# Reciprocal roots on GpSimd, substitution's merge products on VectorE, and a projection slot inside retention

### What does this kernel compute?

```python
def rmsnorm(x, g):
    x32 = x.astype(F32)
    y = x32 * lax.rsqrt(jnp.mean(x32 * x32, axis=-1, keepdims=True) + EPS)
    return (y * g.astype(F32)).astype(x.dtype)

def merge_branches(h, ys, w_branch, w_merge, w_out):
    m = jax.nn.sigmoid(h @ w_merge[0]) * (ys[0] @ w_branch[0])
    for n in range(1, N_BRANCHES):
        m = m + jax.nn.sigmoid(h @ w_merge[n]) * (ys[n] @ w_branch[n])
    return m @ w_out

def hybrid_layer(...):
    h = modulate(rmsnorm(x, p['g_pre_mix']), sh, sc)         # first norm
    y = token_mixer(h, ...)   # one projection, then retention (ret), HGRN2 (hg), attention (at), gated DeltaNet (gd), merged
    x = x + gt * rmsnorm(y, p['g_post_mix'])                 # middle norms: this one
    f = ec_moe(modulate(rmsnorm(x, p['g_pre_ffn']), shf, scf), ...)   # and this one; 16 experts
    x = x + gtf * rmsnorm(f, p['g_post_ffn'])                # output norm
```

### Which lines change?

Three things. (1) In the substitution VectorE itself multiplies three of the merge products, ahead of fixed steps: 0, 11 and 22 in layer 0, 0, 9 and 20 in layer 1; GpSimd keeps the others and all adds to memory. (2) The reciprocal roots of the first norm, the middle norms and the output norm leave ScalarE: its squares are scaled by 1/sqrt(D) and summed, and GpSimd adds epsilon and raises to -0.5, one column at a time, tile by tile. VectorE then waits for its own tile's root, the two squares of the output projection's halves each wait for their half alone, and output stores are issued between the roots. (3) The third projection slot of hg (256 columns, 6 jobs in layer 0 and 4 in layer 1) moves from ahead of retention into it: a job after each of the first tiles, the last but one ahead of the inter-chunk products (beside the scan), the last one ahead of the turning of y (beside the head norm). Retention's state products move from bank 7 to the upper half of bank 6. `proj_pe` and `proj_act` are split, without other change, so that one job (`proj_job_pe`, `proj_job_act`) can be called alone.

```diff
+            if c == mod_beside(L, "hg", 2):
+                return regA[:, 7168:7680], 7, 7
...
-                ins = nc.scalar.activation(XN(i), XF(i), ACT.Square, accum_out=stat[:, i:i + 1])
-            achain(ins)
-            achain(nc.scalar.activation(stat[:, 8:8 + NT], stat[:, 0:NT], ACT.Ln, bias=eps_col, scale=1.0 / D))
-            nc.scalar.activation(stat[:, 16:16 + NT], stat[:, 8:8 + NT], ACT.Exp, scale=-0.5).then_inc(sem("rstd"), 1)
+                nc.scalar.activation(XN(i), XF(i), ACT.Square, scale=D ** -0.5, accum_out=stat[:, i:i + 1]).then_inc(sem("squared"), 1)
...
+        def rsqrt_pool(out, mean):
+
+            pchain(nc.gpsimd.tensor_tensor(out, mean, eps_col.to_broadcast([P, out.shape[1]]), ALU.add))
+            return nc.gpsimd.tensor_tensor(out, out, tab("half").to_broadcast([P, out.shape[1]]), ALU.pow)
+
+        def norm_rstd_pool(pool, L):
+            for i in range(NT):
+                pool.wait_ge(sem("squared"), squared(L) + i + 1)
+                rsqrt_pool(stat[:, 16 + i:17 + i], stat[:, i:i + 1]).then_inc(sem("rstd"), 1)
+
         def norm_scale_dve(dve, L):
-            dve.wait_ge(sem("rstd"), 3 * L + 1)
             for i in range(NT):
+                dve.wait_ge(sem("rstd"), squared(L) + i + 1)
...
+        def hg_gate_jobs(L, place):
+
+            end = len(proj_jobs(L, *GROUP_SLOTS["hg"][2]))
+            if place == "scan":
+                return [end - 2]
+            if place == "norm":
+                return [end - 1]
+            return [place - 1] if 1 <= place <= end - 2 else []
...
-                nc.scalar.activation(DS[:, i, :, :], ps(7, 256).rearrange("p (d c) -> p d c", d=2), ACT.Copy).then_inc(sem("ret_own_evac"), 1)
+                nc.scalar.activation(DS[:, i, :, :], psum[:, 6, 256:512].rearrange("p (d c) -> p d c", d=2), ACT.Copy).then_inc(sem("ret_own_evac"), 1)
...
-                ins = own_state(i, 7, 0, lambda d, h: KDEC[:, i, d, HD * h:HD * h + HD],
+                ins = own_state(i, 6, 256, lambda d, h: KDEC[:, i, d, HD * h:HD * h + HD],
...
                 if i >= 1:
                     own(i - 1)
+                for at in hg_gate_jobs(L, i):
+                    proj_job_pe(pe, L, "hg", 2, at)
...
         def end_pe(pe, L, g):
+            if g == "ret":
+                for at in hg_gate_jobs(L, "scan"):
+                    proj_job_pe(pe, L, "hg", 2, at)
             pe.wait_ge(sem("bd"), 2 * ended("scanned", L, g) + 2)
...
+            if g == "ret":
+                for at in hg_gate_jobs(L, "norm"):
+                    proj_job_pe(pe, L, "hg", 2, at)
             turn_y_pe(pe, L, g, lambda i, b: O_of[g][:, i, P * b:P * b + P])
...
         def end_act(act, L, g):
             O, G, ex, sq, nt = end_views(L, g)
             nc.scalar.activation(ex, G, ACT.Sigmoid).then_inc(sem("sq"), 1)
+            if g == "ret":
+                for at in hg_gate_jobs(L, "scan"):
+                    proj_job_act(act, L, "hg", 2, at)
             bd_act(act, L, g)
             for hf in range(2):
                 a, b = hf * nt // 2, (hf + 1) * nt // 2
                 act.wait_ge(sem("osum"), ended("osum", L, g) + b)
                 nc.scalar.activation(sq[:, a:b], O[:, a:b], ACT.Square).then_inc(sem("sq"), 1)
+            if g == "ret":
+                for at in hg_gate_jobs(L, "norm"):
+                    proj_job_act(act, L, "hg", 2, at)
             act.wait_ge(sem("ss"), ended("ss", L, g) + 1)
...
+        def gd_dve_products(L):
+
+            first = gd_jobs_at(L, "substitution")[0]
+            if first > 1:
+                return {0: first - 1, 11: first, 22: first + 1}
+            return {0: first, 9: first + 1, 20: first + 2}
+
+        def gd_product_dve(dve, L, k):
+            r = gd_keys(L)[k][0]
+            dve.wait_ge(sem("merge_gate"), merge_before(L) + r + 1)
+            dve.wait_ge(sem("branch_out"), 2 * mid_before(L) + k + 1)
+            nc.vector.tensor_tensor(g_mp, g_mp, g_me, ALU.mult).then_inc(sem("merge_prod"), 1)
+
         def gd_merge_pool(pool, L, place):
             for k in gd_jobs_at(L, place):
                 r, (_, half, i) = gd_keys(L)[k]
                 q = i - out_tiles(L)[0]
-                pool.wait_ge(sem("merge_gate"), merge_before(L) + r + 1)
-                pool.wait_ge(sem("branch_out"), 2 * mid_before(L) + k + 1)
-                nc.gpsimd.tensor_tensor(g_mp, g_mp, g_me, ALU.mult).then_inc(sem("merge_prod"), 1)
+                if k not in gd_dve_products(L).values():
+                    pool.wait_ge(sem("merge_gate"), merge_before(L) + r + 1)
+                    pool.wait_ge(sem("branch_out"), 2 * mid_before(L) + k + 1)
+                    nc.gpsimd.tensor_tensor(g_mp, g_mp, g_me, ALU.mult).then_inc(sem("merge_prod"), 1)
                 pool.wait_ge(sem("merge_prod"), merge_before(L) + r + 1)
                 pool.dma_start(m_part[L][tok_tile(q), SLOTW * half:SLOTW * half + SLOTW], g_mp, accum_op=ALU.add).then_inc(sem("prod_added"), 16)
...
-        def gd_substitute_dve():
+        def gd_substitute_dve(dve, L):
 
             for n in range(31):
+                if n in gd_dve_products(L):
+                    gd_product_dve(dve, L, gd_dve_products(L)[n])
                 steps = []
...
             for q, i in enumerate(out_tiles(L)):
+                st = stat[:, 8 * (q % 2):8 * (q % 2) + 8]
+                pool.wait_ge(sem("squared"), mid_squared(L, q, 0))
+                pchain(nc.gpsimd.tensor_tensor(st[:, 2:3], st[:, 0:1], st[:, 1:2], ALU.add))
+                rsqrt_pool(st[:, 4:5], st[:, 2:3]).then_inc(sem("rstd"), 1)
+                pool.wait_ge(sem("squared"), mid_squared(L, q, 1))
+                rsqrt_pool(st[:, 7:8], st[:, 5:6]).then_inc(sem("rstd"), 1)
                 pool.wait_ge(sem("xg_done"), mid_before(L) + q + 1)
                 pool.dma_start(xn_ffn[L][tok_tile(q), :], XN(i)).then_inc(sem("mid_stored"), 16)
...
-                act.wait_ge(sem("jobs_done"), plan.job_no[L, "out", i, 1])
                 st = stat[:, 0:16].rearrange("p (b c) -> p b c", b=2)[:, q % 2, :]
                 if q >= 2:
                     act.wait_ge(sem("mid_done"), mid_before(L) + q - 1)
-                junk = ME[q % 2]
                 for hb in range(2):
-                    achain(nc.scalar.activation(junk, ps(b + hb), ACT.Square, accum_out=st[:, hb:hb + 1]))
-                achain(nc.scalar.activation(st[:, 2:3], st[:, 0:1], ACT.Identity, bias=st[:, 1:2]))
-                achain(nc.scalar.activation(st[:, 3:4], st[:, 2:3], ACT.Ln, bias=eps_col, scale=1.0 / D))
-                nc.scalar.activation(st[:, 4:5], st[:, 3:4], ACT.Exp, scale=-0.5).then_inc(sem("mid_rstd"), 1)
+                    act.wait_ge(sem("jobs_done"), plan.job_no[L, "out", i, hb])
+                    ins = nc.scalar.activation(ME[hb], ps(b + hb), ACT.Square, scale=D ** -0.5, accum_out=st[:, hb:hb + 1])
+                ins.then_inc(sem("squared"), 1)
 
                 act.wait_ge(sem("mid_done"), mid_before(L) + q + 1)
-                achain(nc.scalar.activation(XN(i), XF(i), ACT.Square, accum_out=st[:, 5:6]))
-                achain(nc.scalar.activation(st[:, 6:7], st[:, 5:6], ACT.Ln, bias=eps_col, scale=1.0 / D))
-                achain(nc.scalar.activation(st[:, 7:8], st[:, 6:7], ACT.Exp, scale=-0.5))
+                nc.scalar.activation(XN(i), XF(i), ACT.Square, scale=D ** -0.5, accum_out=st[:, 5:6]).then_inc(sem("squared"), 1)
+                act.wait_ge(sem("rstd"), mid_squared(L, q, 1))
                 nc.scalar.activation(XN(i), XF(i), ACT.Copy, scale=st[:, 7:8]).then_inc(sem("xg_done"), 1)
...
-            for hf, q, i in halves(L):
+            def store(q, i):
                 pool.wait_ge(sem("post_done"), mid_before(L) + q + 1)
                 dst = x_end[tok_tile(i), :] if L < DEPTH - 1 else out[0, tok_tile(i - CT), :]
                 pool.dma_start(dst, XF(i)).then_inc(sem("end_stored"), 16)
-            pool.wait_ge(sem("end_stored"), 16 * (mid_before(L) + len(out_tiles(L))))
+
+            for hf, q, i in halves(L):
+                pool.wait_ge(sem("squared"), post_squared(L, q))
+                rsqrt_pool(stat[:, 16 + q:17 + q], stat[:, q:q + 1]).then_inc(sem("rstd"), 1)
+                if q >= 2:
+                    store(q - 2, i - 2)
+            for hf, q, i in halves(L)[-2:]:
+                store(q, i)
+            if L == DEPTH - 1:
+                pool.wait_ge(sem("end_stored"), 16 * (mid_before(L) + len(out_tiles(L))))
 
         def post_act(act, L):
             nh = len(out_tiles(L)) // 2
-            for hf in range(2):
+            for hf, q, i in halves(L):
                 act.wait_ge(sem(f"ffn_loaded{hf}"), 16 * (mid_before(L) // 2 + nh))
-                c = nh * hf
-                for h2, q, i in halves(L):
-                    if h2 == hf:
-                        ins = nc.scalar.activation(regB[:, 4096 + D * (q - c):4096 + D * (q - c) + D], XN(i), ACT.Square, accum_out=stat[:, q:q + 1])
-                achain(ins)
```

(119 more changed lines are left out.)

### Where does the old version spend its time?

How to read it: one execution, slowest core, us unless ns; L and a number is a source line. 1 busy time by engine, 2 the same in 40 slices (tenths; PEclk the granted TensorE clock), 3 DMA queues, 4 the chain that set the end, 5 groups by cost and what they waited for, 6 DMA issues and landing times.

```text
span 3747.1 us, 41132 instructions
## 1 busy us (share of the span) xinstructions
PE 3174.0 (85%) x17118; PEld 1609.1 (43%) x17118; DVE 831.0 (22%) x1852; ACT 814.1 (22%) x1373; POOL 643.1 (17%) x872
## 2 busy tenths in 40 slices
PE   6998997999797995999999598979997897777774
PEld 3454554564366442333333245445644643222221
DVE  1002223213514015110111203242244403200001
ACT  2113333334112134000000303333241214000001
POOL 0200112001621200112211120130034120111111
PEclk9998988999887987999999799879998898899997
DMA  5231104342320304899999211111024033799996
GB/s 212 90 113 48 37 24 151 130 159 71 74 54 5 124 34 168 316 388 384 390 387 350 73 56 40 57 46 62 34 68 96 7 124 155 278 399 406 400 405 264
DMA packets 241740, 625.59 MB, mean 167 GB/s; under 512 B 48588, under 2 KB 57632, under 8 KB 241472
## 3 DMA queue, kind: packets, MB, share of 16 engines
q1 hardware_dynamic: 217536, 556.87, 39.2%
q0 software_dynamic: 24064, 66.73, 6.3%
HBM read 576.89 MB, written 46.66 MB: 166 GB/s over the span
## 4 chain that ended last, share of the span: by engine, by line
PE 70%; DMA 11%; DVE 5%; issue 5%; ACT 4%; POOL 3%; SPq 3%; DVEq 0%; ACTq 0%; POOLq 0%
PE psum L2599 16%; PE psum L871 12%; DMA ring<-w_exp_down 7%; PE psum L2483 4%; PE psum L2451 4%; PE psum L1429 4%; PE psum L1660 4%; PE psum L1793 3%; SPq L648 2%; POOL regA L1819 1%; PE psum L1675 1%; PE psum L867 1%; PE psum L717 1%; PE psum L1437 1%; PE psum L1693 1%
## 5 line engine op out<-in xcount | busy, mean ns | idle before, releaser
L2599 PE MATMUL psum<-ring,regA 128*32 128x256 f32 (+1 forms) x3072 | 454.4, 502 | 58.3 <-DMA ring<-w_exp_up 35.8
L2599 PE MATMUL psum<-hy,regA 128*32 128x256 f32 (+1 forms) x3072 | 443.3, 494 | 57.1 <-DMA hy<-w_exp_gate 32.1
L871 PE MATMUL psum<-ring,hy 128*128 128x512 f32 (+3 forms) x1312 | 466.9, 516 | 3.4 <-ACT hy L816 3.4
L871 PEld LDWEIGHTS psum<-ring,hy 128*128 128x128 f32 x1312 | 247.3, 192 | 216.9 <-issue 199.1
L2599 PEld LDWEIGHTS psum<-hy,regA 128*32 128x32 f32 (+1 forms) x3072 | 152.3, 124 | 345.7 <-issue 255.6
L2599 PEld LDWEIGHTS psum<-ring,regA 128*32 128x32 f32 (+1 forms) x3072 | 151.7, 126 | 342.5 <-issue 232.5
L1793 PE MATMUL psum<-ring,hy 128*128 128x512 f32 x320 | 146.3, 611 | 35.3 <-ACT regA L1807 35.3
L2695 DVE TENSOR_TENSOR regA<-regA,psum 128x512 f32<-128x512 f32 (+1 forms) x48 | 27.3, 597 | 596.8 <-PE psum L2599 596.8
L1429 PE MATMUL psum<-ring,hy 128*128 128x512 f32 x320 | 143.8, 603 | 3.6 <-DMA ring<-w_merge 3.6
L1660 PE MATMUL psum<-ring,hy 128*128 128x512 f32 x320 | 143.7, 602 | 0.0
L2483 PE MATMUL psum<-ring,hy 128*128 128x512 f32 x320 | 142.6, 606 | 0.0
(11 more groups left out here) (444 smaller groups left out, 4157.4 us busy)
## 6 DMA issues: line engine op xcount, KB each, us to landing
hy<-w_exp_gate SPq DMA_DIRECT2D x60, 2048.0 KB, 13.3
ring<-w_exp_down SPq DMA_DIRECT2D x60, 2048.0 KB, 12.3
ring<-w_exp_up SPq DMA_DIRECT2D x32, 2048.0 KB, 12.3
hy<-w_exp_up SPq DMA_DIRECT2D x32, 2048.0 KB, 16.3
ring<-w_ada SPq DMA_DIRECT2D x24, 2048.0 KB, 7.9
ring<-w_merge SPq DMA_DIRECT2D x16, 2048.0 KB, 8.5
ring<-w_in SPq DMA_DIRECT2D x12, 2048.0 KB, 12.2
ring<-w_out SPq DMA_DIRECT2D x4, 2048.0 KB, 11.2
```

The costliest lines, as they stand in the source:

```text
L871: ins = nc.tensor.matmul(psum[:, n % 2, a:b], hT[:, k, tok_tile(j)], wt[:, k, a:b], start=(k == 0), stop=(k == KB - 1))
L2599: ins = nc.tensor.matmul(psum[cn * g:cn * g + cn, bank + j, 0:width], x[:, 4 * hf + k, c0:c0 + cn], w[:, k, width * g:width * g + width], ...
```

### How fast was the old version?

| | |
|---|---|
| median of 3 runs | 3750.37 us (3747.81 to 3754.61) |
| profiled execution | 3748.86 us, span 3747.1 us |
| TensorE busy | 3174.0 us, 85% |
| VectorE, ScalarE, GpSimd busy | 831.0, 814.1, 643.1 us |
| shares of the chain that ended last | PE 70%, DMA 11%, VectorE 5%, issue 5%, ScalarE 4%, GpSimd 3% |
| GpSimd's merge products (L1819) | 20, median 1.261 us, longest 24.730 us |
| retention, layer 0 | first own transposes 259.39, at's projection starts 307.34 |
| end of layer 0 | output norm's squares from 2080.17, first projection of layer 1 at 2118.08 |
| end of layer 1 | output norm's squares from 3720.86, last output store issued at 3736.70 |

### What was predicted before the run?

TensorE's order was taken to set the end almost everywhere before the last experts. Substitution 29, norms 23 and retention 12 summed to 64 us, so 3750 - 64 = 3686 us, range 3670 to 3706.

### Faster or slower?

The edit saved 1.3% of the run time.

The changed kernel takes 3702.1 us (median of 4 runs, 3692.11 to 3706.37) against 3750.51 before: a ratio of 0.9866, 95% interval 0.9844 to 0.9888, or 48 us less. The profiled execution has a span of 3699.3 us (before: 3747.1).

A forecast was written before the change was run, and what follows sets the result against it.

The forecast's parts named there:

- substitution: Layers 0 and 1: VectorE taking three products removes TensorE's stall on a long GpSimd product; 17 and 12 us, 29 together.
- the store and load of the inverses: Layer 1's substitution: expected as next limit, about 26 us after the substitution's end as in layer 0; 12 us counted.
- The boundary of the layers: Between layers 0 and 1: first product no longer waits for three squares and the last root is short; 8 us.
- the short last root: At the layers' boundary: the last root would be short, part of the 8 us there.
- The first norm: First norm: roots moved from ScalarE to GpSimd; 3 us.
- Middle norms: Both layers: GpSimd's add and power under 1 us, first half's square moved ahead; 3.4 and 2.6 us, 12 over two layers.
- The output norm: Output norm: roots moved from ScalarE to GpSimd; 4 us.
- Retention: Both layers' retention: hg's third-slot jobs moved into TensorE's idle or slow stretches; 12 us together.
- what a job between tiles hides: Retention: each hg job placed between tiles hides about 0.6 us.
- The job beside the scan: Retention: TensorE idles from 282 to 291.86 during the scan, so one job of 3.56 us is free.
- The last experts: End of the kernel: they wait for weights, but the same chain releases their loads, so they move with it.
- The strongest way to a slower kernel: GpSimd's one-column steps cost several microseconds each and gate jobs delay retention, eating 64 us and 10 more: 3760 us; slower 0.02.

### Why the prediction came true, and where its terms were wrong

I forecast a faster kernel at 3686 us, with 3670 to 3706 as the range. It took 3702.1 us. The direction and the main mechanism held; the gain was 48 us where the sum said 64, and several terms of the sum did not come as they were written.

**The main cause of the gain: GpSimd could hardly work while VectorE substituted.** Before, ScalarE's gate, and behind it TensorE, waited in each layer for one GpSimd product of 128x512 that took 24.5 and 24.7 us in place of 1.26, while VectorE issued its short two-input operations back to back. With VectorE's three products put in alone the kernel took 3731.6 us against 3754.2, 23 us less, by the medians the largest of the three parts. That VectorE's stream is the reason is shown by the kernel in which GpSimd kept all products and VectorE only stood still at three steps: the longest product fell to 10.9 us, it was finished 1.12 us after VectorE stopped, and the kernel took 3737.0 us, 17 less than before. The Trainium skill's page "SBUF — State Buffer", section "Who interferes with whom", says that a VectorE instruction with two inputs in that memory contends with a GpSimd instruction that reads it, since the second input comes through the read interface that both share. The trace agrees, and the case adds that the gaps between back-to-back VectorE instructions let almost nothing through: 9.7 us behind them did what takes 0.16 us alone (1.28 less 1.12).

The product doesn't wait for the very end of the substitution either. In both layers of the kernel before it got through some 1.4 us ahead of it, where VectorE's operations had shrunk to 96x87, and then it held VectorE in its turn: of two such operations the first took 0.24 us and the second 1.30. From layer 0, where the product ended at 1013.13:

```profile
1011.76 0.24 DVE L1864 TENSOR_TENSOR regB<-T,regB 96x87 f32<-96x87 f32 x1
1011.92 1.30 DVE L1864 TENSOR_TENSOR regB<-T,hy 96x87 f32<-96x87 f32 x1
```

With VectorE's products at steps 8 and 15, the product that GpSimd began at 1003.64 got through at the same size, and VectorE's operation took 1.30 us there as well.

**The other two parts.** With the roots on GpSimd alone the kernel took 3734.7 us (20 less, 23 expected), with hg's third slot in retention alone 3740.5 us (14 less, 12 expected). "Expected" is the term of the forecast. The three parts add up to 56 us by their medians, and the whole gave 48; the intervals (about 11 us to each side for the sum of the three, if their errors are independent, and 8 for the whole) do not tell these apart.

**The term that failed most: substitution, 29 us forecast.** The stall itself went nearly as forecast: the merge jobs of layer 0 ended 13.4 us earlier (17 forecast), and in layer 1 the second stage of the inverses' products began 14.4 us earlier (12 forecast). There the store and load of the inverses is the next limit, as forecast, but it came 22 us after the substitution's end and not 26. Most of the 3.6 us missing in layer 0 are the clock of one gate job. TensorE stood 2.7 us for VectorE's product at step 22 and then ran that job in 10.15 us, at a granted clock of 0.70. In the changed kernel with the six roots of layer 1's first norm put together, which changes nothing here, TensorE stood for the same 2.7 us, the job took 7.11 us at 1.00, and the stretch was 16.5 us shorter than before. The place of the steps matters little: with them at 8 and 15 in place of 11 and 22 it was 17.3 us shorter. And I had written that VectorE's products lengthen the substitution and not the path; in layer 1 the path now runs through the whole substitution, with VectorE's three products in it (0.69, 0.60 and 0.60 us).

What I left out altogether is what comes next: 5.6 us in layer 0 and 4.5 us in layer 1 were lost again by the first late merge, most of it in the gd tiles. Their work is the same in every kernel; their length goes with TensorE's granted clock. The lines read: start and end, length, busy time and instructions of TensorE, of its weight loads, of VectorE, ScalarE and GpSimd, granted clock, share and rate of the transfers. From the last merge job to the state scan, layer 0 and then layer 1, before:

```profile
1067.10:1190.20 123.10, 107.49 (x1237) 88.45 (x1235) 39.21 (x122) 20.75 (x62) 27.14 (x51) 0.83 0.12 29
2869.10:2974.40 105.30, 88.77 (x1158) 75.86 (x1157) 37.75 (x118) 19.38 (x58) 24.93 (x47) 0.85 0.14 34
```

After:

```profile
1046.10:1172.80 126.70, 111.09 (x1237) 92.57 (x1235) 39.21 (x122) 20.72 (x62) 27.15 (x51) 0.80 0.12 28
2822.50:2937.10 114.60, 95.33 (x1159) 80.42 (x1157) 37.75 (x118) 19.46 (x58) 24.95 (x47) 0.77 0.16 36
```

The kernel with the roots alone, which changes nothing there (its second line is layer 1), and the changed kernel with the products at steps 8 and 15 (layer 0):

```profile
2863.40:2976.70 113.30, 96.94 (x1159) 82.05 (x1157) 37.79 (x118) 19.38 (x58) 24.99 (x47) 0.76 0.13 32
```

```profile
1045.10:1164.60 119.50, 103.83 (x1239) 86.74 (x1237) 39.33 (x122) 20.84 (x62) 27.30 (x51) 0.87 0.13 30
```

With the gd stretch of layer 1 untouched, 0.76 in place of 0.85 alone cost 8.0 us (113.3 and 105.3). In layer 0 the lengths over eight profiled executions run in the order of the clock: 119.5 us at 0.87, 123.1 at 0.83, 123.1 to 124.1 at 0.82, 126.7 at 0.80, 128.0 at 0.79, 128.7 at 0.78. Two of them have the whole change's code in this layer and took 126.7 and 123.5 us, so one execution's clock makes up 3.2 of the 3.6 us lost in these tiles. Whether the change also lowers the clock is open. In layer 0 the three kernels that keep the 24 us stall had 0.82 or 0.83, and the five without it 0.78, 0.79, 0.80, 0.82 and 0.87. In layer 1 the four kernels with VectorE's products had 0.74 to 0.77, the three with the stall 0.76, 0.85 and 0.85, and the one in which VectorE only pauses 0.84. Another part of layer 1's longer stretch is no loss: from TensorE's last gate matmul to the second stage of the inverses' products it is now 11.8 us in place of 7.8, since the merge jobs end before the inverses are there.

**The boundary of the layers, 8 us forecast, 2 measured.** VectorE's first product of the output norm did start 4 us earlier after the first square (2.1 us in place of 6.4). What failed is the short last root: layer 1's first norm needs six, and GpSimd's pairs of one column, 1.19 us each beside VectorE, paced six scalings that had taken 0.68 us each. VectorE turns to the evacuations, which TensorE's third transposed tile waits for, only after the sixth. With one pair of instructions for all six columns the scalings ran at 0.68 us again, and the stretch to layer 1's first projection was 1.8 us shorter. TensorE's last four transposed tiles also took 1.65 us each at a granted clock of 0.55, where they had taken 1.06 at 1.00.

**The first norm, 3 us forecast, nothing seen.** The root was on TensorE's path only for a moment. Before, ScalarE was busy with it until 32.6 us, and TensorE's second job of the modulation began at 33.22; now it began at 31.65, but the third one waited until 36.77 for its weights. The 1.4 us left ahead of the transposes were gone by the second stretch of projections, where both kernels stand at 81.6 us: the first stretch had taken 20.9 us at a granted clock of 1.00 and took 22.6 at 0.92. The four kernels with the root on GpSimd reach that place at 80.0 to 84.5 us, the four with it on ScalarE at 80.2 to 81.6, so no gain can be seen.

**Middle norms, 12 forecast, 11.8 measured.** From the square to VectorE's start it is 1.90 us in place of 4.89, from the second square to the scaling 2.07 in place of 4.30: the two table loads of 1.28 us and two small functions (3.1 us in all) became an add of 0.20 and a power of 0.57 us, and the first half's square moved ahead, 0.7 us. From the squares to VectorE, with both adds and the gaps, GpSimd's part is 1.2 us and not the under 1 us of the forecast. This part is the surest: from the first late merge to the router it is 221.4 to 222.9 us in the four kernels with GpSimd's roots and 226.7 to 228.2 in the four without, in layer 0. The Trainium skill's page "ScalarE: Activation LUTs", section "Table sets: the hidden batching unit", says that a logarithm followed by an exponential needs one table load, since one set has both. This case's trace shows two, one ahead of each (1.28 us at 1444.50 and 1.28 us at 1446.11 in the last middle norm before), so the measurement decides. The output norm won 3 us of the 4 (first square to last store 15.84 and 12.83 us).

**Retention, 12 forecast.** 5.1 and 4.0 us in the stretch itself, 9 in all. What failed is what a job between tiles hides: I had put 0.6 us for each of the six, and it is 0.14 (a tile with its job takes 7.15 us, one without took 3.64, and the job is 3.65). The job beside the scan is free, and the one in the head norm is worth 1 us, as forecast: ScalarE copies it at 294.08, before its root, so the root starts 3.9 us after the between-chunk products in place of 1.3, for a job of 3.6.

**The last experts** kept the lead, as forecast: it was 43.3 us at the router of layer 1 and 47.8 at the last output store.

**The strongest way to a slower kernel** was a power of several microseconds. It takes 0.55 us with VectorE idle, 0.96 beside its scalings and 1.49 to 1.55 beside its two-input operations.

### What carries over to other kernels?

Before a GpSimd operation is put down as cheap by its median, look at its longest one: if VectorE issues two-input operations back to back at that time, the operation can last nearly as long as that stream, and a pause of VectorE of the operation's own length, or doing it on VectorE, gives back most of it (17 and 23 us here). One-column roots are worth moving off ScalarE where a table switch stands on the path, but a row of them paces whoever waits for each; take the columns together where the last of them is not late. Before a gain or a loss of under 10 us in a stretch is explained by the code, read its granted clock, and look for a second kernel with the same code there: a job of 7.11 us took 10.15 in another execution.

### What did the runs show of the hardware that I had not expected?

- A GpSimd product issued into VectorE's back-to-back stream made next to no progress: 9.7 us in it, then 1.12 us alone, of 1.28 in all. Left alone with the stream it got through at the 96x87 operations near its end, and one of these took 1.30 us in place of 0.24.
- One power on GpSimd costs 0.55 us for one column and 1.34 us for six, and up to 1.55 us for one column beside VectorE.
- The granted clock of the same 1,237 or so small matmuls was between 0.78 and 0.87 from one execution to the next, and the stretch took 128.7 to 119.5 us. The two levels beneath it are seen in single tiles of the kernel before: the same group of products took 1.47 us at 0.50 (1.2 GHz) in the first three and 0.81 us at 1.00 (2.4 GHz) in the fourth and fifth.
- After the same wait of 2.74 us for VectorE, the same gate job of 16 matmuls ran at 0.70 in 10.15 us in one execution and at 1.00 in 7.11 us in another.
- A transfer issued by GpSimd while VectorE substituted took 8.56 us to land; the median of its line is 4.2 us, and the longest in each of five other kernels 7.1 to 7.5. Why isn't known; it was not tried apart.
